# Eight own-token blocks projected before the first norm, and every own block scaled by its tokens' norm factors as it leaves PSUM

### What does this kernel compute?

```python
h = rmsnorm(h_res, norm1_g[l])          # x * rsqrt(mean(x*x) + EPS) * g
proj = h @ w_in[l]
(fq, fk, fv, f_logit, gq, gk, gv, b_logit, a_logit, gz, gate_logit) = jnp.split(proj, IN_SPLIT, axis=-1)
fq = rmsnorm(fq.reshape(B_, L, FOX_HEADS, FOX_HEAD_DIM), fox_q_norm_g[l])
qkv = jax.nn.silu(causal_dwconv(jnp.concatenate([gq, gk, gv], axis=-1), gdn_conv_w[l]))
...  # attention on fq, fk, fv; gated delta rule on gq, gk, gv
o_b = rmsnorm(o_b, gdn_norm_g[l]).astype(x.dtype) * jax.nn.silu(gz.reshape(B_, L, GDN_HEADS, GDN_HEAD_DIM))
gates = jax.nn.sigmoid(gate_logit).reshape(B_, L, N_BRANCH, D)
mixed = gates[:, :, 0] * y_a + gates[:, :, 1] * y_b
h_res = h_res + mixed @ w_out[l]
...  # norm2 and the gated MLP
```

### Which lines change?

Eight own units (fq and the first half of gq) go to the head of the list: three before the sum of the squares, five between that and "first". They are multiplied with x times the gains, which GpSimd writes into h_own as soon as x has landed, in place of ScalarE's eight copies of the normed values. Each own group of four is taken by VectorE, which multiplies it by the norm factors of its tokens (halved for z and the gates); ScalarE then makes only the tanh of the z and gate groups. The weights of the ring, loaded in order of use, change order with the list. The own steps after the third quarter of kv units 1 to 15 are gone, and those of units 17 to 23 stay. The load of the parameters moves to the head of SyncE's queue.

```diff
@@ -74,6 +74,8 @@
 OWN_GROUPS = len(OWN_UNITS) // BANK_BLOCKS
+TANH_GROUPS = [g for g in range(OWN_GROUPS) if OWN_UNITS[g * BANK_BLOCKS][0] in ("z", "ga", "gb")]
+EARLY_OWN = 2 * BANK_BLOCKS
 
@@ -89,8 +91,10 @@
 
-    steps = [("split", 0), ("split", 1), ("first", 0), ("stat_in", 0)]
     own = [("own", i) for i in range(len(OWN_UNITS))]
+    steps = own[0:3] + [("n1_sum", 0), own[3], ("split", 0), own[4], ("split", 1)] + own[5:EARLY_OWN]
+    steps += [("first", 0), ("own_take", 0), ("own_take", 1), ("stat_in", 0)]
+    own = own[EARLY_OWN:]
     side = []
@@ -135,7 +139,7 @@
                     steps.append(("split", u + 1))
-            if u and (q == 1 or (q == 3 and u % 2)):
+            if u and (q == 1 or (q == 3 and u >= len(KV) - 8 and u % 2)):
                 own_step()
@@ -246,6 +250,7 @@
         h_own = sb(ctx, "h_own", [P, KD, Q_IN])
+        r_own = sb(ctx, "r_own", [P, 2, Q_IN])
         gate = [sb(ctx, f"gate{s}", [P, KD, OWN]) for s in range(2)]
@@ -481,6 +486,7 @@
         def _(sp):
+            sp.dma_start(prm[:], params).then_inc(sem("params_loaded"), 16)
             for i in range(X_PARTS):
@@ -534,15 +540,19 @@
         def _(pool):
-            pool.dma_start(prm[:], params).then_inc(sem("params_loaded"), 16)
-            pool.wait_ge(sem(f"x_loaded{X_PARTS - 1}"), 16)
+            for i in range(X_PARTS):
+                pool.wait_ge(sem(f"x_loaded{i}"), 16)
+            pool.wait_ge(sem("params_loaded"), 16)
+            gains = prm[:, PARAM["norm1"]:PARAM["norm1"] + KD].unsqueeze(2).broadcast_to([P, KD, Q_IN])
+            nc.gpsimd.tensor_tensor(h_own[:], x_in[:, :, QI0:], gains, ALU.mult).then_inc(sem("pool_start"), 1)
             pool.dma_start(cst[:], consts).then_inc(sem("const_loaded"), 16)
             pool.dma_start(sel_raw[:], selects).then_inc(sem("selects_loaded"), 16)
-            nc.gpsimd.memset(v_tok[64:TP, :, :], 0.0).then_inc(sem("v_tok_zeroed"), 1)
-            pool.wait_ge(sem("v_tok_zeroed"), 1)
+            pool.wait_ge(sem("pool_start"), 1)
+            nc.gpsimd.memset(v_tok[64:TP, :, :], 0.0).then_inc(sem("pool_start"), 1)
+            pool.wait_ge(sem("pool_start"), 2)
             for rows in (n_hl, g_hl, b_hl):
-                nc.gpsimd.memset(rows[2 * R_GRP:P, :].bitcast(F32), 0.0).then_inc(sem("rows_zeroed"), 1)
-            pool.wait_ge(sem("rows_zeroed"), 3)
+                nc.gpsimd.memset(rows[2 * R_GRP:P, :].bitcast(F32), 0.0).then_inc(sem("pool_start"), 1)
+            pool.wait_ge(sem("pool_start"), 5)
             def solve_after(j):
@@ -613,7 +623,7 @@
 
-            def first(_):
+            def n1_sum(_):
 
@@ -621,6 +631,8 @@
 
+            def first(_):
+                pe.wait_ge(sem("n1_rooted"), 2)
                 pe.wait_ge(sem("small_lo"), 1)
@@ -652,6 +664,8 @@
                 wait_loaded(pe, ("own", i))
+                if i == 0:
+                    pe.wait_ge(sem("pool_start"), 1)
                 wide = OWN_UNITS[i][0] == "gq"
...
@@ -1039,7 +1053,6 @@
             def first(_):
-                act.wait_ge(sem("params_loaded"), 16)
                 for k in range(KD):
@@ -1048,6 +1061,7 @@
                 nc.scalar.copy(small_hi[:], small_raw[:]).then_inc(sem("small_hi"), 1)
+                act.wait_ge(sem("params_loaded"), 16)
                 for half in range(2):
@@ -1056,7 +1070,6 @@
                     act.wait_ge(sem("n1_h"), k + 1)
-                    nc.scalar.copy(h_own[:, k, :], h32[:, k % 2, QI0:])
                     nc.scalar.copy(h_hi[:, k, :], h32[:, k % 2, :]).then_inc(sem("n1_hi"), 1)
@@ -1144,18 +1157,15 @@
                 what, j = OWN_UNITS[group * BANK_BLOCKS]
-                act.wait_ge(UNIT_USED, (group + 1) * BANK_BLOCKS)
+                if group not in TANH_GROUPS:
+                    return
                 blocks = slice(j, j + BANK_BLOCKS)
-                w = Q_IN if what == "gq" else OWN
-                src = ps[:, 4 + group % 2, 0:BANK_BLOCKS * w]
-                if what in ("fq", "gq"):
-                    mm = nc.scalar.copy(flat((fq if what == "fq" else q_in)[:, blocks, :]), src)
-                elif what == "z":
-                    nc.scalar.activation(flat(o_raw[:, blocks, :]), src, ACT.Copy, scale=0.5)
-                    mm = nc.scalar.activation(flat(z[:, blocks, :]), src, ACT.Tanh, scale=0.5)
+                act.wait_ge(sem("own_taken"), group + 1)
+                if what == "z":
+                    dst, src = z[:, blocks, :], o_raw[:, blocks, :]
                 else:
-                    mm = nc.scalar.activation(flat(gate[what == "gb"][:, blocks, :]), src, ACT.Tanh, scale=0.5)
-                mm.then_inc(sem("own_taken"), 1)
+                    dst = src = gate[what == "gb"][:, blocks, :]
+                nc.scalar.activation(dst, src, ACT.Tanh).then_inc(sem("own_tanh"), 1)
 
@@ -1365,6 +1375,9 @@
                 dve.wait_ge(sem("n1_inverted"), 2)
+                for i, factor in enumerate((1.0, 0.5)):
+                    nc.vector.tensor_scalar(r_own[:, i, :], root1[:, QI0:], factor, None, ALU.mult
+                                            ).then_inc(sem("n1_inverted"), 1)
                 for k in range(KD + 1):
@@ -1507,6 +1520,19 @@
 
+            def own_take(group):
+
+                what, j = OWN_UNITS[group * BANK_BLOCKS]
+                dve.wait_ge(UNIT_USED, (group + 1) * BANK_BLOCKS)
+                if group == 0:
+                    dve.wait_ge(sem("n1_inverted"), 4)
+                blocks = slice(j, j + BANK_BLOCKS)
+                w = Q_IN if what == "gq" else OWN
+                dst = {"fq": fq, "gq": q_in, "z": o_raw, "ga": gate[0], "gb": gate[1]}[what][:, blocks, :]
+                factor = r_own[:, group in TANH_GROUPS, Q_IN - w:].unsqueeze(1).broadcast_to([P, BANK_BLOCKS, w])
+                src = ps[:, 4 + group % 2, 0:BANK_BLOCKS * w].rearrange("p (j t) -> p j t", t=w)
+                nc.vector.tensor_tensor(dst, src, factor, ALU.mult).then_inc(sem("own_taken"), 1)
+
             def q_conv(_):
...
@@ -1638,7 +1664,7 @@
                 elif n == 2:
-                    dve.wait_ge(sem("own_taken"), OWN_GROUPS)
+                    dve.wait_ge(sem("own_tanh"), len(TANH_GROUPS))
                     nc.vector.scalar_tensor_tensor(z[:], z[:], 1.0, o_raw[:], ALU.add, ALU.mult
```

More of the change, by code:

```diff
@@ L691, in spread @@
             def spread(select, rows):
-                pe.wait_ge(sem("rows_zeroed"), 3)
+                pe.wait_ge(sem("pool_start"), 5)
                 for half in range(2):
@@ L754, in aqk @@
                 mm.then_inc(SIDE_READY, 1)
-            do = dict(first=first, kv=kv, own=own, k_sum=k_sum, tok=tok_turn, q_norm=q_norm, fq_norm=fq_norm,
+            do = dict(n1_sum=n1_sum, first=first, kv=kv, own=own, k_sum=k_sum, tok=tok_turn, q_norm=q_norm, fq_norm=fq_norm,
                       k_norm=k_norm, fk_sum=fk_sum, fk_norm=fk_norm, head_g=head_g, head_b=head_b, mats=mats,
@@ L1576, in turn_v @@
                 dve.wait_ge(SIDE_READY, SIDE_NO[("turn_v", b)] + 1)
-                dve.wait_ge(sem("v_tok_zeroed"), 1)
+                dve.wait_ge(sem("pool_start"), 2)
                 nc.vector.tensor_copy(chunks(v_tok[0:T, :, b * P:(b + 1) * P]),
@@ L1599, in fox_in @@
                     nc.vector.tensor_copy(fq_head[rows, side::2, :], fq[rows, :, :]).then_inc(sem("fq_head"), 1)
-            do = dict(fox_in=fox_in, solve=lambda j: solve(dve, nc.vector, 0, j), first=first, stat_in=stat_in, gates_a=gates_a, gates_b=gates_b, gates_c=gates_c, gates_d=gates_d,
+            do = dict(own_take=own_take, fox_in=fox_in, solve=lambda j: solve(dve, nc.vector, 0, j), first=first, stat_in=stat_in, gates_a=gates_a, gates_b=gates_b, gates_c=gates_c, gates_d=gates_d,
                       gates_e=gates_e, take=take, take_rest=take_rest, silu=silu, k_root=k_root, tok=tok_turn, q_conv=q_conv,
```

### Where does the old version spend its time?

How to read it: one execution, slowest core, us unless ns; L and a number is a source line. 1 busy time by engine, 2 the same in 40 slices (tenths; PEclk the granted TensorE clock), 3 DMA queues, 4 the chain that set the end, 5 groups by cost and what they waited for, 6 DMA issues and landing times.

```text
span 581.0 us, 9630 instructions; the slowest of 8 cores (571.8 to 581.0 us)
## 1 busy us (share of the span) xinstructions
PE 503.2 (87%) x3900; PEld 443.9 (76%) x3900; DVE 399.8 (69%) x665; ACT 222.3 (38%) x365; POOL 198.6 (34%) x141
## 2 busy tenths in 40 slices
PE   0399998998999989999669799999998997788986
PEld 0299997998989989999547688999898754444543
DVE  2865896883177766679977442599406399999995
ACT  3554415332543424421013312111221585756651
POOL 1742221313112212239870020000013395565674
PEclk9999999999989999999877855799898998988989
DMA  8906342544433434434000640300498999978200
GB/s 227 306 3 180 111 142 87 135 120 135 133 122 109 147 88 148 127 107 146 11 8 27 190 134 20 127 2 1 146 324 287 296 333 329 320 240 252 117 0 19
DMA packets 32160, 83.59 MB, mean 144 GB/s; under 512 B 12067, under 2 KB 12067, under 8 KB 32117
## 3 DMA queue, kind: packets, MB, share of 16 engines
q1 hardware_dynamic: 26072, 80.55, 44.0%
q10 hardware_dynamic: 5693, 1.15, 1.1%
q0 software_dynamic: 352, 1.28, 0.8%
HBM read 81.62 MB, written 1.36 MB: 143 GB/s over the span
## 4 chain that ended last, share of the span: by engine, by line
PE 43%; DVE 41%; issue 6%; ACT 5%; DMA 4%; ACTq 0%; SPq 0%; DVEq 0%; POOLq 0%
PE ps L597 11%; DVE mlp_lo L478 7%; PE ps L947 7%; DVE conv_out L1479 5%; PE ps L646 4%; DVE ff_conv L1791 4%; DVE ff_u_lo L1811 3%; DVE tanh_out L445 2%; PE ps L878 2%; DVE conv_out L449 2%; PE ps L902 2%; PE ps L851 2%; PE ps L860 2%; DVE ff_conv L1788 2%; PE ps L913 2%
## 5 line engine op out<-in xcount | busy, mean ns | idle before, releaser
L552 POOL TENSOR_TENSOR w_lo<-ring,w_hi 128x1024 fp32r<-128x1024 f32 x24 | 59.0, 2461 | 154.2 <-ACT w_hi L1039 154.0
L597 PE MATMUL ps<-h_hi,w_hi 128*128 128x264 f32 x384 | 83.0, 298 | 4.1 <-POOL w_lo L552 4.1
L597 PE MATMUL ps<-h_lo,w_hi 128*128 128x264 f32 x384 | 78.8, 287 | 0.0
L597 PE MATMUL ps<-h_hi,w_lo 128*128 128x264 f32 x384 | 78.8, 287 | 0.0
L646 PE MATMUL ps<-h_own,ring 128*128 128x66 f32 (+1 forms) x576 | 68.1, 272 | 0.0
L646 PEld LDWEIGHTS ps<-h_own,ring 128*128 128x128 f32 x576 | 67.3, 192 | 0.0
L597 PEld LDWEIGHTS ps<-h_hi,w_hi 128*128 128x128 f32 x384 | 61.3, 192 | 5.3 <-POOL w_lo L552 4.4
L478 POOL TENSOR_TENSOR mlp_lo<-ring,mlp_hi 128x1024 fp32r<-128x1024 f32 x10 | 25.7, 2569 | 103.8 <-ACT mlp_hi L1299 103.8
L597 PEld LDWEIGHTS ps<-h_lo,w_hi 128*128 128x128 f32 x384 | 60.3, 190 | 0.0
L597 PEld LDWEIGHTS ps<-h_hi,w_lo 128*128 128x128 f32 x384 | 60.3, 191 | 0.0
L1479 DVE SCALAR_TENSOR_TENSOR conv_out<-conv_in,prm,conv_out 128x528 f32<-128x528 f32 x48 | 47.7, 994 | 1.5
(11 more groups left out here) (278 smaller groups left out, 1090.1 us busy)
## 6 DMA issues: line engine op xcount, KB each, us to landing
ring<-in_w_units SPq DMA_DIRECT2D x86, 512.0 KB, 5.3
late<-in_w_units SPq DMA_DIRECT2D x8, 2048.0 KB, 10.6
m_mem<-in_w_units SPq DMA_DIRECT2D x4, 2048.0 KB, 10.0
v_mem<-in_w_units SPq DMA_DIRECT2D x4, 1536.0 KB, 10.7
x_in<-in_x_t SPq DMA_DIRECT2D x4, 528.0 KB, 8.9
x_t_blocks<-tri_solved SPq DMA_DIRECT2D x6, 96.0 KB, 3.8
sel_raw<-in_selects POOLq DMA_DIRECT2D x1, 512.0 KB, 10.8
small_raw<-in_w_small SPq DMA_DIRECT2D x1, 384.0 KB, 11.4
```

Source lines behind the costliest of these rows:

```text
L552: nc.gpsimd.tensor_tensor(w_lo[:, u % 2, :], ring[:, slot, :], w_hi[:, u % 2, :].bitcast(F32), ALU.subtract).then_inc(sem("w_lo"), 1)
L597: mm = nc.tensor.matmul(out[:, half, :], a(s, k), x[:, k, half * HL:(half + 1) * HL], start=start and n == 0, stop=stop and n == 2)
```

### How fast was the old version?

| | before |
|---|---|
| time, median of 3 runs | 582.04 us (581.59 to 582.23) |
| profiled execution, its own time | 582.9 us |
| its span on the slowest core (core 3) | 581.0 us |
| spans of the eight cores | 571.8 to 581.0 us |
| busy share of the span: PE, DVE, ACT, POOL | 87%, 69%, 38%, 34% |
| own units, L646 on PE | x576 records, 68.1 us busy |
| kv units and logits, L597 on PE | three rows of x384: 83.0, 78.8, 78.8 us busy |

### Faster or slower?

Change in run time: +2.3%.

The changed kernel takes 595.67 us (median) where the kernel before takes 581.82 us: a ratio of 1.0228, with a 95% interval of 1.0174 to 1.0283. It is some 13 us slower. Each time in this document is the median of all runs of a kernel, a few of which fell into a slower state of the chip (one of the four of the changed kernel, 621.68 us), while each ratio and its interval are taken from the fast runs alone. The profiled execution took 593.53 us; its slowest core, core 5, spans 591.7 us.

A forecast was written before the change was run, and what follows sets the result against it. TensorE was taken to set the pace where the change acts. The terms -13.7 + 7.5 - 1.3 + 2 gave -5.5 us, so 576.5 us, range 571.5 to 581.0.

The forecast's parts named there:

- The eight units take 13.7 us off the path when they leave the window: Between the kv products: removing eight own units at 1.71 us each from a full TensorE saves 13.7 us.
- The 2 us charged for VectorE's added work: In the window: VectorE's seven takes from PSUM and fuller stretches cost 2 us.
- Ten weight units must land first, and the first kv product starts 7.5 us later: At the front: two more weight units (1.05 MB, 3.3 us) must land; the product starts 7.5 us later than 26.54.
- The own units keep up with the landings, the last ending near 34 us: At the front: the last own unit lands near 32.3 us and ends near 34 us.
- the slow start: At the first kv product: TensorE takes 0.73 us against 0.49 us for a pair of matmuls.
- The 1.3 us that this product was to win back from a TensorE already running: At the first kv product: TensorE, already running, loses its slow start, about 1.3 us back.
- The rival that was named: At the front: slow own units delay the norm chain, "first" starts at 39 to 40 us, VectorE adds 3; 584 us; slower 0.08.
- The norm chain: At the front: sums move from 16.4 to about 20 us; the 10 us chain ends near 30 us, hidden.
- Behind the window: After the window: the stages just move with it, with no gain or loss of their own.

### Why was the prediction wrong?

The forecast was 576.5 us, 5.5 us faster; the changed kernel took 595.7 us. In what follows, the window is the stretch from the end of the first kv product to the end of the last, and its early part ends where ScalarE splits the weights of the tenth kv unit.

**The main cause.** The change moves TensorE work from a place where it cost little to one where it costs double and holds everything back. The kernel went from 581.8 to 595.7 us (ratio 1.0228, 1.0174 to 1.0283). With seven eighths of the moved products left out and their loads kept, the changed kernel took 584.9 us (ratio 1.0032, 0.9998 to 1.0065): 11.4 us of the 13, by the two ratios, are the products at the front. With seven eighths of eight own units left out of the window of the kernel before, it took 578.3 us instead of 582.1 (ratio 0.9936, 0.9914 to 0.9958): only 3.7 us of the 12.0 come back there.

**The eight units take 13.7 us off the path when they leave the window: wrong, and the step that turned the sign.** It was read from a TensorE that was busy for 20.00 of 20 us. That showed that TensorE had no pauses, not that the kernel waited for it: VectorE's chain (conv, gates, q_conv) ran level with it. With the own units cut, the early window took 72.5 us instead of 72.4 us, though TensorE had 6.0 us less to do in it, and TensorE's waits over 96 us of one core grew from 5.8 to 12.0 us. With 12 us of VectorE's conv left out instead, the early window took 67.6 us. In the changed kernel the window as a whole, on the mean of eight cores, is 240.5 us against 239.8, with eight units fewer in it. The 2 us charged for VectorE's added work were about right: cutting the units where they stood took 1.7 us off the window, the change added 0.7 us, so by these differences that work cost some 2.4 us. It is the credit that was mis-sized.

**Ten weight units must land first, and the first kv product starts 7.5 us later: right for the loads.** With most of the products left out, it started at 33.3 us instead of 26.3 on the mean, 7.0 us later.

**The own units keep up with the landings, the last ending near 34 us: wrong by 10 to 11 us on the slowest cores.** I took the slow start to be a matter of the first few matmuls, and priced the early own units at the 1.71 us of the window. They ran at 3.4 us each, all eight of them on four cores, and the first kv product started at 44.4 to 45.1 us there. The 1.3 us that this product was to win back from a TensorE already running came to 0.9 us on the mean. The start from idle isn't the whole reason for the slow rate. With 20 matmuls of ones ahead, TensorE was at full rate by 7 us, and then the granted clock was at 0.50 (1.2 GHz instead of 2.4) from 17 to 44 us on one core, busy for all of these 27 us. Units of 66 or 70 columns, waiting for their weights now and then, didn't hold the full clock, with a gap ahead of them or without. With one matmul of 264 columns behind each, five cores of eight kept it, and the kernel was no faster, since three lost it. Why they lose it, by the narrow matmuls or by the waits, stays open. The Trainium skill, "TensorE: Matmul & The Clock Gate", section "What's actually happening", says that half rate is the default and that activity releases it; the trace agrees for the start from idle. It also has the gate set by how busy TensorE has been of late; the trace doesn't agree in so far as TensorE, busy for 17.00 of 17 us, stayed at half. The same page, section "HAM oscillation — how this bites in real kernels", has a kernel with few output rows fall back to half rate in waits for transfers of 3 to 5 us between its bursts of matmuls, and advises to do all inner tiles between two waits or to pad the rows. Here, with 25 matmuls of ones ahead, one core lost the clock behind a wait of 2.14 us, which is in line with it, and two lost it at 19 us behind waits of at most 1.31 and 1.88 us.

**The rival that was named** (own units at the slow rate in the gaps between landings, the norm chain waiting behind them, the first kv product at 39 to 40 us, 584 us) had the slow rate right. It fell short in both sizes: the rate stayed low for all eight units on four cores, with TensorE busy for 17.00 of 17 us and no gaps to hide them in, and the window gave back nothing.

**The norm chain**, from the sums of the squares to the first normed values, was said to be hidden, with the sums at 20 us and its end near 30 us. The sums came at 25.6 us, since the three units ahead of them ran at the slow rate too, and the chain took 11.3 us instead of 10; 2.6 us of it are the two new operations that scale the norm factors. It was done at 37.0 us. On the core where the first kv product waited until 44.4 us for TensorE's own units, it was hidden. On the four cores that started at 37.2 to 37.9 us it was not: the product started 0.15 us behind the chain's end there, so a full rate behind the sums alone would not have brought it below some 37 us.

**Behind the window** 4.3 us came back on the mean (296.2 to 291.9 us), where none were forecast. In the other runs that keep the change it was 0.8 to 4.0 us. I didn't follow this up.

One suspicion fell: q_conv, VectorE's conv of q, had moved among the gate steps and lengthened the early window from 72.4 to 77.2 us. Put back, it gave that back and took it again later, and the time stayed at 594.4 us.

### What carries over to other kernels?

A full engine isn't the one that the kernel waits for: ask what the next engine's chain would do if the full one had less, by the chain of waits in that very stretch, before crediting a removed instruction at its full duration. Here that chain, from 57 to 96 us of the kernel before, was VectorE's for at least 68%, though TensorE had no pause there. Idle time at the front is no gift of the same size as the work put there: price such work at the rate that the engine shows there, and by what must land first. Where cores run at different clocks, the slowest sets the time, so a cure that works on five of eight is none.

### What did the runs show of the hardware that was not expected?

- On four cores TensorE stayed at half rate for 29 us (15.35 to 44.44 us on one of them) although it was busy for nearly all of them (11.65 of the 12 us to 27 us, 17.00 of the 17 behind). The granted-clock column of those stretches reads 1.00; only the duration of an own unit, 3.4 against 1.71 us, shows it. Where a change of the clock had been recorded before (with the matmuls of ones ahead), the column read 0.50 for the same durations.
- The same program gave two groups of cores: the rate doubled behind the sums of the squares on four (first kv product at 37.2 to 37.9 us) and not on the other four (44.4 to 45.1 us).
- Where TensorE has more pauses in the window, it also spends more time at half clock: in the kernel before, the granted clock was at half for 5.1 us between 60 and 270 us on the mean core; with the eight own units cut it was 12.8 us, in the changed kernel 15.3 us.
